# The chunk mask of the attention scores: from mask products on TensorE to a store by VectorE

### What does this kernel compute?

```python
cid = jnp.where(pos < N_META, 0, (pos - N_META) // CHUNK + 1)      # CHUNK = 64, N_META = 16
def block(i):
    ...
    s = jnp.einsum('bqhmd,bkhmd->bhmqk', qb, kf)
    mask = cid[None, :] <= qc[:, None]
    p = jax.nn.softmax(jnp.where(mask, s, NEG_INF), axis=-1)       # NEG_INF = -1e30
    a = p[:, :, 0] - lam * p[:, :, 1]
    return jnp.einsum('bhqk,bkhe->bqhe', a, vf)
```

### Which lines change?

Each accumulation of a scores' tile ends with its own product (`stop=True`). The 64 small products that added -1e30 to the masked square, the two tiles they read and the setting of these tiles are gone. Instead VectorE, once the scores are there, stores -1e30 to the square of both maps with one memset, waits for it, and then takes the maxima. That is one memset of 64 partitions x 128 elements per head and block, 32 in all.

```diff
@@ scores(a, t) on TensorE
-                last = []
                 for m, P in enumerate(maps):
                     ...
                     if t < 3:
                         bank = scores_ps[:, 2 * (t % 2) + m, :]
-                        mm(bank[:, 0:PW[t]], q, K[:, 0:PW[t]], start=True, stop=False)
-                        last.append(bank[:, PW[t] - 64:PW[t]])
+                        ins = mm(bank[:, 0:PW[t]], q, K[:, 0:PW[t]], start=True, stop=True)
                     else:
                         mm(scores_ps[:, 2 * m, 0:HT], q, K[:, 0:HT], start=True, stop=True)
-                        mm(scores_ps[:, 2 * m + 1, 0:HT], q, K[:, HT:T], start=True, stop=False)
-                        last.append(scores_ps[:, 2 * m + 1, HT - 64:HT])
-                for m, P in enumerate(maps):
-                    ins = mm(last[m], mki[P, :], mkk[P, :], start=False, stop=True)
+                        ins = mm(scores_ps[:, 2 * m + 1, 0:HT], q, K[:, HT:T], start=True, stop=True)
@@ start of VectorE's list
-            V.memset(mki[:].bitcast(f32), 0.0)
-            own(V.memset(mkk[:].bitcast(f32), 0.0))
-            for m in range(2):
-                V.memset(mki[64 * m:64 * m + 1, 0:64].bitcast(f32), 1.0)
-                V.memset(mkk[64 * m:64 * m + 1, :].bitcast(f32), -BIG)
@@ maxima(a, t) on VectorE
                 dve.wait_ge(s_qk, 4 * a + t + 1)
                 if t < 3:
                     b = 2 * (t % 2)
+                    late = scores_ps[0:64, b:b + 2, PW[t] - 64:PW[t]]
+                else:
+                    late = scores_ps[0:64, :, HT - 64:HT].rearrange("p (m a) b -> p m a b", m=2)[:, :, 1, :]
+                own(V.memset(late, -BIG))
+                if t < 3:
                     ins = V.tensor_reduce(stat[:, 2 * t:2 * t + 2], scores_ps[:, b:b + 2, 0:PW[t]], AX, ALU.max, negate=True)
```

More of the change, by code:

```diff
@@ L224, in program @@
         var = at("var", [128, 2, TT + 1])
-        mki = at("mki", [128, 128], f32r)
-        mkk = at("mkk", [128, 64], f32r)
         ch = at("ch", [128, KT, S], f32r, start=base)
```

### What does the profiler show before the change?

One profiled execution on the slowest core, in us unless ns is written; L12 is line 12 of the kernel. 1 busy time (PEld: TensorE's weight loads), 2 busy tenths in 40 slices (PEclk: granted clock), 3 DMA queues, 4 the chain that ended last, 5 costly groups with the idle time before them and its releaser, 6 DMA issues.

```text
span 1562.9 us, 25443 instructions
## 1 busy us (share of the span) xinstructions
PE 1532.4 (98%) x9972; PEld 1368.4 (88%) x9972; DVE 1126.0 (72%) x1590; ACT 665.2 (43%) x1035; POOL 35.3 (2%) x66
## 2 busy tenths in 40 slices
PE   7999999999999999999999999999999999999998
PEld 7998988898999999999988888878788888888887
DVE  5899888888655577777774548897748988787123
ACT  5223455556662443334333344753646432333112
POOL 0000000100000000000000001000000000000000
PEclk9999999999999999999999999999999999999999
DMA  6323222222223333232223243322122233232321
GB/s 176 82 81 91 72 55 55 55 73 64 68 68 103 87 86 103 81 106 82 77 70 108 77 121 87 81 54 68 55 82 81 81 107 106 82 107 94 108 81 54
DMA packets 235295, 131.63 MB, mean 84 GB/s; under 512 B 20921, under 2 KB 228677, under 8 KB 235221
## 3 DMA queue, kind: packets, MB, share of 16 engines
q1 hardware_dynamic: 234836, 130.40, 29.7%
q0 software_dynamic: 384, 0.20, 0.1%
HBM read 128.48 MB, written 2.10 MB: 84 GB/s over the span
## 4 chain that ended last, share of the span: by engine, by line
PE 77%; DVE 15%; ACT 6%; issue 1%; DMA 0%; DVEq 0%; ACTq 0%
PE psP L677 25%; PE psS L677 22%; PE psP L742 8%; DVE conv L2059 7%; PE psS L1353 4%; PE psP L1353 4%; PE psP L699 4%; PE psP L1044 3%; DVE wl L1956 2%; PE psP L1221 1%; ACT prob L1512 1%; PE psS L1221 1%; ACT wh L1405 1%; PE psP L805 1%; DVE stat L2093 1%
## 5 line engine op out<-in xcount | busy, mean ns | idle before, releaser
L1956 DVE TENSOR_TENSOR wl<-raw,wh 128x2048 fp32r<-128x2048 f32 x124 | 284.1, 2291 | 178.3 <-ACT wh L1405 176.5
L677 PE MATMUL psP<-xh,wh 128*128 128x258 f32 (+2 forms) x1296 | 320.3, 312 | 13.8 <-ACT qkv L1499 8.9
L1405 ACT ACTIVATE wh<-raw 128x2048 fp32r<-128x2048 f32 x124 | 237.2, 1913 | 209.5 <-PE psS L1353 74.3
L677 PE MATMUL psP<-xh,wl 128*128 128x258 f32 (+2 forms) x1296 | 315.9, 308 | 0.0
L677 PE MATMUL psP<-xl,wh 128*128 128x258 f32 (+2 forms) x1296 | 315.3, 308 | 0.0
L677 PEld LDWEIGHTS psP<-xh,wh 128*128 128x128 f32 x1296 | 211.8, 191 | 30.3 <-issue 8.0
L677 PEld LDWEIGHTS psP<-xl,wh 128*128 128x128 f32 x1296 | 211.3, 190 | 12.0 <-issue 0.2
L677 PEld LDWEIGHTS psP<-xh,wl 128*128 128x128 f32 x1296 | 211.2, 190 | 11.9
L677 PE MATMUL psS<-xh,wh 128*128 128x258 f32 (+2 forms) x768 | 186.7, 307 | 0.4 <-DVE hT L1985 0.4
L677 PE MATMUL psS<-xh,wl 128*128 128x258 f32 (+2 forms) x768 | 185.9, 307 | 0.0
L677 PE MATMUL psS<-xl,wh 128*128 128x258 f32 (+2 forms) x768 | 185.6, 306 | 0.0
(11 more groups left out here) (463 smaller groups left out, 2440.1 us busy)
## 6 DMA issues: line engine op xcount, KB each, us to landing
raw<-in_w_in_dram SPq DMA_DIRECT2D x76, 512.0 KB, 5.0
raw<-in_w_up_dram SPq DMA_DIRECT2D x44, 512.0 KB, 4.9
raw<-in_ffn_up_dram SPq DMA_DIRECT2D x44, 512.0 KB, 5.0
raw<-in_ffn_down_dram SPq DMA_DIRECT2D x22, 512.0 KB, 4.1
raw<-in_w_out_dram SPq DMA_DIRECT2D x16, 512.0 KB, 4.7
raw<-in_w_down_dram SPq DMA_DIRECT2D x16, 384.0 KB, 3.6
raw<-in_w_down_dram SPq DMA_DIRECT2D x16, 320.0 KB, 4.0
raw<-in_w_conv_out_dram SPq DMA_DIRECT2D x8, 512.0 KB, 4.6
```

The lines of the kernel that those rows point to most:

```text
L677: ins = mm(ps[0:rows, a, 0:nn], W[:, s, half, k, 0:rows], Y[:, k, c0 + a * nn:c0 + (a + 1) * nn], start=(k == 0 and p == 0), stop=(k == KT ...
L1405: fn(wh[:, n % 2], raw[:, n % 2], ACT.Copy).then_inc(s_hi, 1)
L1956: V.tensor_tensor(wl[:, n % 2], raw[:, n % 2], wh[:, n % 2].bitcast(f32), ALU.subtract).then_inc(s_lo, 1)
```

### How long did it take before?

| what | value |
|---|---|
| timed runs, median of 3 (lowest to highest) | 1564.25 us (1564.01 to 1564.69) |
| span of the profiled execution | 1562.9 us |
| granted TensorE clock, mean over the span | 0.996 |
| TensorE matmuls busy, whole span | 1532.4 us (98%) |
| VectorE busy, whole span | 1126.0 us (72%) |
| ScalarE busy, whole span | 665.2 us (43%) |
| 318 to 353 us (one turn of the heads): TensorE, VectorE, ScalarE busy | 33.74, 30.33, 19.98 of 35.00 us |
| 450 to 500 us (after the heads): TensorE, VectorE, ScalarE busy | 50.00, 30.06, 16.33 of 50.00 us |

### What was expected?

VectorE's list was taken to bound about seven head turns, TensorE the last ones and everything after. Memsets adding 5 us, less 1 us saved on TensorE, gave +4 us: 1568.0 us, between 1561.5 and 1571.0 us.

### Faster or slower?

The kernel needs nearly the same time, 0.46% more.

The changed kernel took 1570.43 us, median of 5 runs (1569.34 to 1572.29), against 1564.01 us (1562.46 to 1564.69) of the kernel before, timed beside it (5 runs). The medians lie 6.4 us apart, the means of the runs 7.1 us and the lowest times 6.9 us; taken over all runs the kernel is 1.0046 times as long, 95% interval 1.0035 to 1.0057. The profiled execution after took 1572.29 us, with a span of 1570.5 us, at a mean granted clock of 0.994.

The account below looks back on a forecast made before the run.

Parts of the forecast that it names:

- the bottleneck: In the heads: VectorE's list limits about seven turns, TensorE the last ones and everything after.
- the price of a memset: On VectorE ahead of the maxima: 0.165 us, about 0.03 us of wait, some PSUM allowance; estimated 0.24 us.
- The memset of block 1: In each head: expected hidden under block 0's exponentials, the other three counting in full, 0.72 us per head.
- the 1 us taken off for TensorE: Last head, where TensorE has no gaps: removed mask products, 0.32 us a pair, about 1.3 us per head, save 1 us.
- the gain of 10 us: Rival: TensorE's projection-slot loop sets the turn, eight heads save 1.3 us each, about 1554 us; chance of over 0.2% faster 0.15.
- The direction: Whole kernel: slower by over 0.2% at chance 0.60, within 0.2% at 0.25.
- the main term: Heads, VectorE: added memsets cost 0.72 us per head, 5 us over seven heads.

### Why was the prediction wrong in size?

**The cause.** The change made the kernel 6.4 us slower (1564.01 to 1570.43 us), mainly because its 32 memsets lie on VectorE's list, and that list sets the pace of the heads. Three of the four memsets of a turn (the pipeline's step from one head to the next) stand on the chain of waits (at 302.13, 311.41 and 324.34 us in the profile after). With the memsets added to the kernel before and all mask products kept, the time rose by 4.8 us, from 1564.16 to 1568.94 us, and the lowest times by 5.7 us (1562.51 to 1568.22 us); with neither memsets nor products it was 1563.89 us. With every memset issued twice a turn of the heads grew by another 0.83 us, about as much as the first memsets had cost (0.76 to 0.81 us).

**Right: the bottleneck, and the price of a memset.** The prediction took VectorE's list as the limit of seven turns and counted three of four memsets in each, at 0.24 us, 0.72 us in all. The turns with TensorE at its full clock grew by 0.76 to 0.81 us. A memset of 64 x 128 elements takes 0.165 us, and the reduction (the maxima) begins 0.20 us after it began. Its own start comes about 0.06 us later than the reduction's had: the reduction began 0.02 us behind the end of the last convolution product (305.68 to 305.70 us), the memset 0.08 us behind it (311.33 to 311.41 us). That makes 0.26 us, times three is 0.78 us. The prediction came near with 0.24 us partly by luck: it allowed something for PSUM, but the row reads 0.165 us there as in SBUF, and the extra time stands in the gap ahead of the memset. The memset of block 1 is hidden as forecast: from the first maxima of a head to the next split of weights VectorE took 4.66 us before and 4.65 us after, as its wait ahead of that split shrank from 0.47 to 0.33 us. Over seven turns the stores cost 5.5 us (244.67 us with stores and products against 239.16 us with neither), where the prediction said 5 us. The whole span gives 5.9 us: two runs in which the clock did not fall in these turns, one with the stores and a quarter of the products and one with neither, have spans of 1566.6 and 1560.6 us, 6.0 us apart, of which 0.1 us lies ahead of the first store. So 0.4 us of stores fall outside the seven turns that the prediction counted.

The Trainium skill (VectorE: DVE Perf Modes, section "Rules for kernel authors") says of chained VectorE operations to "Minimize op *count*, not sems". The trace agrees on the count: one more operation with a row of 0.165 us cost the turn 0.26 us. What the wait for its result costs by itself no run here shows.

**Wrong: the 1 us taken off for TensorE.** The prediction priced a pair of mask products at 0.32 us, from its start to the next work, and took 1 us off for the last head. It was right that the products in the other heads were off the path, but the price was wrong by a factor of ten. Without the products the next work came 0.03 us earlier (0.66 us after the scores instead of 0.69 us, and 0.03 and 0.04 us earlier at two other places); an idle gap marked "issue" grew from 0.16 to 0.36 us in their place. The distance from start to start charged the products with time that passed without them too; what TensorE does in that gap no view shows. With neither products nor memsets the last head, from the maxima of block 0 to the split behind it, took 29.43 us against 29.51 us before: 0.08 us saved, not 1 us. At 0.03 us a pair, 32 pairs come to 1 us (an estimate), so the gain of 10 us that the prediction held possible was not there to be had, even if TensorE had set the turn.

**Missing: the clock.** The prediction had no term for TensorE's clock. VectorE's delay passes over ScalarE, which runs its list in order, to TensorE: ScalarE empties the projection slot only after exponentials that wait for the delayed maxima. So TensorE's longest wait for its slot grew from 1.90 to 2.48 us in one turn and from 1.01 to 1.78 us in another. With the stores added and all products kept these waits were 2.41 and 1.65 us, with neither stores nor products 2.00 and 1.13 us, so the stores make most of the growth. Over 5 us behind the first wait the granted clock averaged 0.50 after the change (0.66 before), behind the second 0.66 (1.00 before). TensorE then came late with the scores and VectorE waited 2.49 and 1.20 us for them (1.43 and 0 us before), so these two turns grew by 1.75 and 1.86 us instead of 0.8 us. In the profiled pair the account closes: the clock took 3.50 us of seven turns after the change (248.17 against 244.67 us with stores and a full clock) and 1.50 us before (240.66 against 239.16 us), so 5.5 us of stores and 2.0 us of clock make the 7.5 us by which the turns grew. Over all runs the clock's part is smaller and varies from run to run: 1562.5 us at a mean clock of 0.998 and 1564.5 us at 0.996 are both times of the kernel before, unchanged. That the longer waits bring more falls is likely from the traces but not shown: the kernel with the stores and all products had the longer waits and no fall in its profiled run.

The Trainium skill (TensorE: Matmul & The Clock Gate, section "HAM oscillation — how this bites in real kernels") describes a kernel whose waits for transfers send TensorE back to its lower clock again and again. The traces here agree that the falls come behind its waits, but the length of the wait alone does not tell: with stores and products TensorE waited 2.41 us at the same place and the clock stayed at 1.00.

**The sum.** Forecast: 5 us for the memsets, less 1 us, +4 us and 1568.0 us. Measured by terms: 5.9 us for the memsets and 0.1 us saved on TensorE (1562.46 us for the fastest run before, 1562.40 us for the fastest with neither memsets nor products). What is left of the measured difference, 0.6 us by the medians (6.4 us) and 1.3 us by the means of all runs (7.1 us), is put down to the clock; it is a remainder and not measured by itself. The forecast was too low by the 0.9 us that was not saved, by 0.9 us on the memsets, and by the clock, which it had put at nothing. The direction and the main term were right for the reason given.

### What carries over to other kernels?

Before work is moved between engines, ask which list of instructions sets the turn and what the moved work costs on that list, in starts and not in busy time; 0.40 us of busy TensorE that nobody waited for were cheaper than a store of 0.165 us on the list that everybody followed. What a removed instruction frees is not its distance to the next one: look for an "issue" gap beside it, which may grow into its place as it did here. And where a delay makes TensorE wait longer, reckon with its clock as a further term that varies from run to run.

### What did the runs show of the hardware that was not expected?

- A pair of small products behind other products cost TensorE 0.03 to 0.04 us of its list at three places, though its rows show 0.40 us of busy time and 0.32 us to the next start.
- The row of a VectorE memset of 128 elements per partition reads 0.165 us in SBUF and in PSUM alike; the difference to the 0.26 us that it costs stands in the gaps ahead of it and behind it.
- TensorE's clock fell to 1.2 GHz behind waits of 1.78 and 1.90 us in some runs and held behind 2.41 us in another; a fall made the turn of the heads 1.1 to 2.4 us longer (36.11 against 35.00 us, 38.00 against 35.61 us).
- The kernel before has two levels of time, about 1562.5 us at mean clocks of 0.997 to 0.999 and about 1564.4 us at 0.996. A difference of 2 us between kernels like these is only worth reading beside the clock of each run.
